# The final stage by halves of the columns: two engines copy turned pieces out of four banks, and each piece is stored by itself

## The edit

The ten pieces are now taken by halves: all five token tiles of columns 0 to 511, then all five of columns 512 to 1023. TensorE turns a piece once the four column blocks of its half are scaled, in four buffers of one bank each. VectorE copies the even pieces and ScalarE the odd ones; the first two copies of VectorE stand between its scalings, after blocks 5 and 7. SyncE stores each piece by itself when it is copied, ten transfers in all: eight of 256 KB and two of 64 KB, in rows of 2 KB, where the two transfers before had rows of 4 KB.

```diff
-            with stage(nc, "xr_done", "tr_done", "ya_done", "out_done") as (xr_done, tr_done, ya_done, out_done), ExitStack() as st:
+            with stage(nc, "xr_done", "tr_done", "yv_done", "ys_done", "out_done") as (xr_done, tr_done, yv_done, ys_done, out_done), ExitStack() as st:
                 y = sb("y", [P, 5, D], at=st)
-                pt = [ps(f"pt{i}", 2, st) for i in range(2)]
+                pt = [ps(f"pt{i}", 1, st) for i in range(4)]
                 block = st.enter_context(nc.Block())
+                pieces = [(t, h) for h in range(2) for t in range(5)]
+
+                def copied(engine, n):
+                    engine.wait_ge(ys_done if n % 2 else yv_done, n // 2 + 1)
 
                 @block.sync
                 def _(sp):
-                    sp.wait_ge(ya_done, 10)
-                    sp.dma_start(o["y_p"][0].rearrange("(t p) d -> p t d", p=P), y[:, 0:4, :]).then_inc(out_done, 16)
-                    sp.dma_start(o["y_s"].rearrange("b i d -> (b i) d"), y[0:NSMP, 4, :]).then_inc(out_done, 16)
-                    sp.wait_ge(out_done, 32)
+                    for n, (t, h) in enumerate(pieces):
+                        cols = slice(h * 512, (h + 1) * 512)
+                        copied(sp, n)
+                        dst = o["y_p"][0, t * P:(t + 1) * P, cols] if t < 4 else o["y_s"].rearrange("b i d -> (b i) d")[:, cols]
+                        sp.dma_start(dst, y[0:TOKT[t][1], t, cols]).then_inc(out_done, 16)
+                    sp.wait_ge(out_done, 160)
 
                 @block.vector
                 def _(dve):
+                    def out(n):
+                        t, h = pieces[n]
+                        r = TOKT[t][1]
+                        dve.wait_ge(tr_done, n + 1)
+                        dve.tensor_copy(y[0:r, t, h * 512:(h + 1) * 512], pt[n % 4][0:r, 0, :]).then_inc(yv_done, 1)
+
                     for c in range(DC):
                         dve.scalar_tensor_tensor(x[:, c, :], x[:, c, :], vecs[:, 48 + c:49 + c], rs[:, :], ALU.mult,
                                                  ALU.mult).then_inc(xr_done, 1)
-                    for n in range(10):
-                        t, h = divmod(n, 2)
+                        if c in (5, 7):
+                            out(c - 5)
+                    for n in range(4, 10, 2):
+                        out(n)
+
+                @block.scalar
+                def _(act):
+                    for n in range(1, 10, 2):
+                        t, h = pieces[n]
                         r = TOKT[t][1]
-                        dve.wait_ge(tr_done, n + 1)
-                        dve.tensor_copy(y[0:r, t, h * 512:(h + 1) * 512], pt[n % 2][0:r, 0, :]).then_inc(ya_done, 1)
+                        act.wait_ge(tr_done, n + 1)
+                        act.activation(y[0:r, t, h * 512:(h + 1) * 512], pt[n % 4][0:r, 0, :], ACT.Copy).then_inc(ys_done, 1)
 
                 @block.tensor
                 def _(pe):
-                    pe.wait_ge(xr_done, DC)
-                    for n in range(10):
-                        t, h = divmod(n, 2)
+                    for n, (t, h) in enumerate(pieces):
                         t0, r = TOKT[t]
-                        if n >= 2:
-                            pe.wait_ge(ya_done, n - 1)
+                        pe.wait_ge(xr_done, 4 * h + 4)
+                        if n >= 4:
+                            copied(pe, n - 4)
                         for k in range(4):
-                            mm = pe.transpose(pt[n % 2][0:r, 0, k * P:(k + 1) * P], x[:, 4 * h + k, t0:t0 + r], ident[:, :])
+                            mm = pe.transpose(pt[n % 4][0:r, 0, k * P:(k + 1) * P], x[:, 4 * h + k, t0:t0 + r], ident[:, :])
                         mm.then_inc(tr_done, 1)
```

## The program it belongs to

```python
def rmsnorm(x, g):
    xf = x.astype(jnp.float32)
    y = xf * lax.rsqrt(jnp.mean(xf * xf, axis=-1, keepdims=True) + EPS)
    return (y * g.astype(jnp.float32)).astype(x.dtype)
...
        return rmsnorm(x, final_g), jnp.stack(kv_rows), jnp.stack(win_bufs), jnp.stack(hg_states)
...
    y_prompt, kv_p, win_p, hg_p = trunk(x_prompt, c_prompt, prompt_past)
    y_sample, kv_s, win_s, hg_s = trunk(x_sample, c_sample, sample_past)
```

## Baseline

| | us |
|---|---|
| time, median of 3 runs | 3281.62 (3279.41 to 3281.9) |
| profiled execution, its own time | 3281.45 |
| its span in the profile | 3279.7 |
| PE busy | 3015.7 (92%) |
| DVE busy | 1347.5 (41%) |
| ACT busy | 964.3 (29%) |
| POOL busy | 57.4 (2%) |

### One profiled run, no edit

How to read it: one execution, slowest core, us unless ns; L and a number is a source line. 1 busy time by engine, 2 the same in 40 slices (tenths; PEclk the granted TensorE clock), 3 DMA queues, 4 the chain that set the end, 5 groups by cost and what they waited for, 6 DMA issues and landing times. The chain is left out here.

```text
span 3279.7 us, 58783 instructions
## 1 busy us (share of the span) xinstructions
PE 3015.7 (92%) x24911; PEld 2855.5 (87%) x24911; DVE 1347.5 (41%) x2793; ACT 964.3 (29%) x1594; POOL 57.4 (2%) x32
## 2 busy tenths in 40 slices
PE   6999998989679898999989999888985998899997
PEld 4999998878469898999989999887873998899997
DVE  3332334356355454333343333443553635433334
ACT  2222222344243233222232222332443413322222
POOL 0000000000030000000000000000000300000000
PEclk7999999899889899999989999989997998899998
DMA  6746224431542335332256522263215425232331
GB/s 201 248 133 205 85 81 148 99 116 53 116 123 79 112 114 194 107 90 85 83 176 202 159 84 87 88 177 99 65 51 150 100 70 158 65 90 85 91 89 62
DMA packets 523703, 378.65 MB, mean 115 GB/s; under 512 B 43058, under 2 KB 469448, under 8 KB 522131
## 3 DMA queue, kind: packets, MB, share of 16 engines
q1 hardware_dynamic: 490068, 303.10, 32.3%
q10 hardware_dynamic: 33376, 71.83, 6.4%
HBM read 344.10 MB, written 39.07 MB: 117 GB/s over the span
## 5 line engine op out<-in xcount | busy, mean ns | idle before, releaser
L192 DVE TENSOR_TENSOR w_lo<-w_raw,w_hi 128x1024 fp32r<-128x1024 f32 (+1 forms) x390 | 480.8, 1233 | 1096.8 <-ACT w_hi L187 1096.6
L187 ACT ACTIVATE w_hi<-w_raw 128x1024 fp32r<-128x1024 f32 (+1 forms) x390 | 405.7, 1041 | 1312.6 <-PE pa L204 681.0
L204 PE MATMUL pa<-nhi,w_hi 128*128 128x272 f32 x1408 | 297.6, 293 | 29.1 <-DVE nlo L247 27.3
L204 PE MATMUL pa<-nhi,w_lo 128*128 128x272 f32 x1408 | 293.1, 290 | 0.0
L204 PE MATMUL pa<-ghi,w_hi 128*128 128x272 f32 x1408 | 291.4, 288 | 1.3 <-DVE glo L794 1.3
L204 PE MATMUL pg<-nhi,w_lo 128*128 128x272 f32 x1408 | 292.5, 289 | 0.0
L204 PE MATMUL pa<-nlo,w_hi 128*128 128x272 f32 x1408 | 292.5, 289 | 0.0
L204 PE MATMUL pg<-nhi,w_hi 128*128 128x272 f32 x1408 | 292.3, 289 | 0.0
L204 PE MATMUL pg<-nlo,w_hi 128*128 128x272 f32 x1408 | 291.5, 289 | 0.0
L204 PE MATMUL pa<-ghi,w_lo 128*128 128x272 f32 x1408 | 291.4, 288 | 0.0
L204 PE MATMUL pa<-glo,w_hi 128*128 128x272 f32 x1408 | 290.2, 288 | 0.0
(11 more groups left out here) (351 smaller groups left out, 4611.4 us busy)
## 6 DMA issues: line engine op xcount, KB each, us to landing
w_raw<-in_ffn_w_in SPq DMA_DIRECT2D x352, 192.0 KB, 2.8
ada_raw<-in_ada_w ACTq DMA_DIRECT2D x26, 2048.0 KB, 9.8
w_raw<-in_w_in SPq DMA_DIRECT2D x156, 192.0 KB, 3.0
w_raw<-in_ffn_w_out SPq DMA_DIRECT2D x128, 192.0 KB, 2.7
w_raw<-in_ffn_w_in SPq DMA_DIRECT2D x176, 128.0 KB, 2.9
ada_raw<-in_ada_w SPq DMA_DIRECT2D x10, 2048.0 KB, 15.3
w_raw<-in_ffn_w_out SPq DMA_DIRECT2D x160, 128.0 KB, 2.4
w_raw<-in_w_in SPq DMA_DIRECT2D x94, 128.0 KB, 3.1
```

The source lines that it names most:

```text
L187: act.activation(self.hi[slot][:, 0:k, :], self.raw[slot][:, 0:k, :], ACT.Copy).then_inc(self.hi_done, 1)
L192: dve.tensor_tensor(self.lo[slot][:, 0:k, :], self.raw[slot][:, 0:k, :], self.hi[slot][:, 0:k, :].bitcast(F32), ALU.subtract).then_inc(sel ...
L204: mm = pe.matmul(out[:, half, 0:HALF], w[slot][:, k0 + n, :], x[:, n, half * HALF:(half + 1) * HALF], start=(n == 0 and w is self.hi and x ...
```

## A guess before measuring

The prediction took one serial chain of scaling, turning and storing in the last 23 us to set the end. Last copy 3 us sooner and storing 4.5 us shorter gave about 7.4 us less: 3274.3 us, range 3272.5 to 3277.0.

## On the chip

The kernel needs nearly the same time, 0.3% less.

The changed kernel takes 3268.6 us (median of 14 runs, 3264.93 to 3276.54), the kernel before 3279.07 us in the same comparison (14 runs, 3272.91 to 3281.9). The ratio is 0.997, with a 95% interval of 0.9962 to 0.9978: 9.8 us less, between 7.2 and 12.5. The profiled execution has a span of 3270.2 us, 9.5 less than before. From here on "the stage" is the stretch from VectorE's first scaling to the end of the span. It took 3279.7 - 3256.78 = 22.92 us before and takes 3270.2 - 3256.09 = 14.11 us now: 8.81 us of the 9.5 lie in it. The other 0.7 us lie ahead of it, where no instruction of the engines' work is changed.

The account below looks back on a forecast made before the run.

Parts of the forecast that it names:

- Where the stage is bound: Last 23 us of the 3279.7 us span: one chain of scaling, turning and storing all at once sets the end.
- The early start: Start of turning: TensorE waits for four scalings at 0.78 us, not eight, so it starts near 3259.9 and not 3262.5.
- The turning: TensorE's ten pieces: six at 0.85 us, four at 0.67, 0.3 more for the first, 8.1 us; last copy near 3268.7.
- The stores: After the last copy: the queue keeps up, only the last 64 KB stays behind; end 3.5 us later, not 8.0.
- The doubt about a backlog of 1 to 3 us: Stores: 2 KB rows well under 400 GB/s, or ten issues bunching up, would give back 1 to 3 us.
- The way to a slower time: Ten stores: serialised fixed cost above 1.6 us each, storing over 16 us, time near 3284; slower by over 0.2%: chance 0.04.
- The base: Whole kernel: the time before, 3281.62 us, median of three runs, from which the forecast cut was subtracted.
- My two terms, 3 and 4.5 us: Final stage: last copy 3 us sooner, and 4.5 us less from last copy to end; sum given as about 7.4.

## Looking back

### Why the prediction was wrong

The kernel got faster, as forecast, but by more: 3268.6 us lies below the forecast range of 3272.5 to 3277.0 around 3274.3. In what follows, "the final stage" is the stretch from VectorE's first scaling to the end of the span; it took 22.92 us before and 14.11 after, 8.81 less. A piece is one of the ten parts that TensorE turns. Besides these two kernels six variants of them were profiled, once each.

**The main cause.** The ten stores run under the turning and copying, where the kernel before stored 2 MB behind the last copy, in 6.8 us to landing. With nothing but its stores changed to ten, the kernel before shortened its final stage from 22.92 to 17.23 us, 5.69 of the 8.81 us; its whole time fell by 2.0 to 8.2 us over ten runs. TensorE's start after four scalings is the second: with it undone the changed kernel's stage was 16.79 us and not 14.11, 2.68 us. Between these two steps lie 0.44 us for four banks, the second copying engine and the order by halves (17.23 to 16.79, with the late start). So 5.69 + 0.44 + 2.68 = 8.81.

These shares depend on the order in which the parts are put in. With the two stores of before put back into the changed kernel the stage was 18.24 us, so that there the ten stores are worth 4.13 us and the earlier and faster turning 4.68. With ten stores in all of them, the early start is worth 2.68 us with four banks and two copying engines, but only 0.86, the order by halves included, with two banks and VectorE alone (17.23 against 16.37). There VectorE scales and copies in turn, TensorE stands still and the stores run dry, and the banks and the second engine are worth 2.26 us (16.37 against 14.11).

**Where the stage is bound: right for the kernel before.** I read its last 23 us as one chain of scaling, turning and storing at once. Its trace bears that out. In the changed kernel the last 4.1 us hang on the train of stores.

**The early start: right.** I forecast 2.6 us from four scalings at 0.78 us. TensorE started 2.79 us sooner: four scalings took 2.88 us and eight 5.67, since they start 0.70 us apart, though one alone lasts 0.78. The copies also left TensorE's path, as forecast: its forty transposes ran in one stretch.

**The turning: the step that failed.** I forecast that turning would take 8.1 us, six pieces at 0.85 us and four at 0.67. It took 6.46 us. The 0.85 was right for a granted clock of 0.5. The 0.67 was no pace: in the kernel before a piece waited for the copy that freed its bank, so that the row holds the time from a start after a wait to the end of the last transpose. At a granted clock of 1.0, back to back, copies started 0.43 to 0.44 us apart. The clock also rose 3.9 us after the first transpose, not 5.4 as in the profile before. Turning, with the last copy (0.59 us on ScalarE, where I took 0.7), came out 1.7 us shorter than my 8.8.

The Trainium skill, "TensorE: Matmul & The Clock Gate", Part 4: PE-mode transpose, states beside figures for bf16 that the full clock does not engage for transposes. The traces here, with fp32, differ, and they decide: TensorE did nothing but transposes in the final stage, and its granted clock went from 0.5 to 1.0 there in every one of the eight kernels, 3.9 us after the first transpose in the changed kernel.

**The stores: the mechanism right, the queue missed.** I forecast that the end would come 3.5 us behind the last copy instead of 8.0. It comes 4.1 us behind it, and 2.5 us in the kernel before with ten stores, where the pieces come slowly. I had compared 0.65 us for 256 KB with pieces every 0.67 to 0.85 us and found that the queue keeps up. With full pieces every 0.44 us it does not: the DMA engines were busy at a share of about 1.0 for 4.4 us, and the last 64 KB landed in 2.9 us instead of 1.6; I had taken 2.2. From there to the end I took 1.2 us, counted from the landing of the 2 MB. The store of the samples behind it landed later (6.7 us after 3272.15), 0.9 us before the end, and 0.9 us it was in the changed kernel.

It is no line on SyncE: with the last store issued by ScalarE right behind its copy, the stage took 14.13 us. So the two misses are tied: faster turning was largely paid back in the queue. With TensorE's clock raised early by added transposes the last copy came 0.42 us sooner and the end 0.12. In that kernel, in the one with the last store on ScalarE and in the one with the late start the end came 9.1 to 9.2 us behind the first store, as in the changed kernel. Why this length is so steady is not shown: the DMA engines were not full all the time (a share of 0.41 from 3263 to 3264 in the changed kernel).

Issued by SyncE while the engines had room, 64 KB landed in 1.6 us and 256 KB in 2.1. The Trainium skill, "DMA: Bandwidth & Descriptors", Anatomy of one DMA, puts about 2.0 us of fixed cost on a transfer, with bytes over 436 GB/s on top, measured for transfers issued by GpSimd; an estimate from that page for 64 KB is 2.15 us, and the traces here show somewhat less. For 2048 KB the same estimate is 6.8 us, and 6.8 was measured.

**The doubt about a backlog of 1 to 3 us: half right.** Rows of 2 KB moved at 385 GB/s, near the 397 to 414 of the long rows. A backlog came all the same, of 1.6 us, from the pace of the pieces and not from the rows: the last five issues stood 0.47 to 0.50 us apart, and the bytes piled up behind them. The way to a slower time, a fixed cost above 1.6 us a store taken one by one, did not show: the stores overlapped, and ten of them were through 9.2 us after the first issue.

**The base: the larger part of the miss.** I subtracted from 3281.62 us, the median of three runs. Fourteen runs of the kernel before gave 3279.07. That is 2.55 of the 5.7 us between forecast and time; the stage's terms, 8.81 against 7.4, are 1.4. (My two terms, 3 and 4.5 us, add up to 7.5.) The turning alone would have moved the forecast to 3272.6, just inside the range; the base alone would have moved it to 3271.7, outside. The remaining 1.7 us are inside the interval of the comparison (7.2 to 12.5 us less) and inside the scatter of the unchanged work: in eight profiles it ended anywhere between 3251.66 and 3258.37 us. Whether some of it belongs to the change stays open: the medians of four of the variants lie 5.7 to 7.1 us above the changed kernel's, though their stages are only 2.3 to 4.1 us longer. The range, 4.5 us wide, had no room for that scatter.

### What to carry to other kernels

A store that waits for all of its data is the first thing to split: here most of its 8.0 us behind the last copy went under other work, and 2.5 to 4.1 us stayed. Count what comes out against what the DMA engines can carry. Here ten stores ran at 387 GB/s at best; once pieces of 256 KB came every 0.44 us, a last copy 0.42 us sooner moved the end by only 0.12. Take the pace of an engine from back-to-back instructions at the clock in question, never from a row in which each piece waits for the last copy, and take the base of a forecast of 0.2% from the scatter of the untouched part.

### What the runs showed of the hardware

- Four fp32 transposes of 128 columns took 0.85 us at a granted clock of 0.5 and 0.43 to 0.44 at 1.0 in a row; started after a wait at 1.0 they took 0.66 to 0.67 us.
- The rise of the clock is not fixed. With the same TensorE program it came 5.4 us after the first transpose in one execution and 4.7 in another (the kernel before, and the same with its stores by pieces); with the transposes in one stretch 3.7 to 4.7 us, over five kernels; with TensorE standing still between pieces (busy 0.17 of one window) 7.6 us. Before the first transpose TensorE had stood idle for 2.3 to 8.0 us.
- Ten stores of 2.1 MB in all, in rows of 2 KB, ran at up to 387 GB/s in a slice of 1 us; issued by SyncE 0.47 to 0.50 us apart late in the changed kernel they overlapped, and 64 KB landed in 1.6 us when the engines had room and in 2.5 to 3.0 behind others; behind full engines it was 2.9 issued by SyncE and 3.0 issued by ScalarE.
